# A streaming-encoder block on eight cores: rows scaled on VectorE, g without the shift, pooled sums in blocks of 512, pool_w folded from round 2

## The chip, the cores and the metric

One Trainium2 chip, all 8 cores. Each core computes one of the 8 batch items from the same program; nothing is exchanged between them. The metric is the device time in microseconds of the slowest core, from the kernel's start to its end. Below, TensorE, VectorE, ScalarE, GpSimd and SyncE are the engines (PE, DVE, ACT, POOL and SP in the profile's rows), and "us from the span's start" is the time axis of all rows.

## The reference

One layer, D = 1024, 2048 tokens per batch item, 4 retention heads of 128, chunks of 64, pooling windows 2, 4, 8, 16 for four groups of 128 channels:

```python
def _pool_branch(u, w_group, scale):
    ...
    cs = jnp.cumsum(uf, axis=1)
    for gi, w in enumerate(POOL_WINDOWS):
        cg = cs[..., sl]
        lag = jnp.pad(cg[:, :S - w], ((0, 0), (w, 0), (0, 0)))
        mean = (cg - lag) / jnp.minimum(t, float(w))
        outs.append(mean - uf[..., sl])
    pooled = jnp.stack(outs, axis=2).astype(u.dtype)
    mixed = jnp.einsum('bsgc,gcd->bsgd', pooled, w_group).reshape(B, S, POOL_WIDTH)
    return mixed * scale

def _mixer(h, positions, w_in, b_branch_gate, pool_w, pool_scale,
           w_branch_pool, w_branch_ret, w_out):
    proj = h @ w_in
    u_pool, q, k, v, g_ret, gate_logits = jnp.split(proj, cuts, axis=-1)
    y_pool = _pool_branch(u_pool, pool_w, pool_scale) @ w_branch_pool
    y_ret = _retention_branch(q, k, v, g_ret, positions) @ w_branch_ret
    gates = jax.nn.sigmoid(gate_logits + b_branch_gate).reshape(B, S, N_BRANCHES, D_MODEL)
    merged = gates[:, :, 0] * y_pool + gates[:, :, 1] * y_ret
    return merged @ w_out

def reference(...):
    mod = jax.nn.silu(c) @ ada_w[l] + ada_b[l]
    sh_m, sc_m, gt_m, sh_f, sc_f, gt_f = [m[:, None, :] for m in jnp.split(mod, N_MOD, axis=-1)]
    h = _rmsnorm(x, mix_pre_g[l]) * (1.0 + sc_m) + sh_m
    y = _mixer(h, positions, ...)
    x = x + gt_m * _rmsnorm(y, mix_post_g[l])
    h = _rmsnorm(x, ffn_pre_g[l]) * (1.0 + sc_f) + sh_f
    y = jnp.square(jax.nn.relu(h @ w_ff1[l])) @ w_ff2[l]
    x = x + gt_f * _rmsnorm(y, ffn_post_g[l])
```

_retention_branch rotates q and k by position, multiplies scores by a decay, carries a state over the chunks, normalises each head's output and multiplies it by silu(g_ret).

## The kernel before

Every engine's program is written out by hand, in the order in which it runs; engines meet only at counting semaphores, and a wait holds everything behind it on that engine. The 2048 tokens are 16 tiles t of 128 (NT) and 4 blocks b of 512 (NB). Matmuls are in bf16; weights are f32 in memory and are cast on the way by loads that GpSimd issues (the software queue), 1 MB in bf16 a slab; x, small tables and results move on SyncE's hardware queue.

Stage 1, the rows. SyncE loads x tile t into one of four buffers xr once GpSimd has scaled the tile four before (L294). ScalarE sums its squares (square, L922). GpSimd makes srs = (mean square + eps)^-0.5 with two small operations (power, L384 and L388) and scales the rows, xnb = xr * srs (L403), then loads w_g, w_q, w_k and w_v between tiles. TensorE transposes xnb in eight pieces (x_turn, L597) into PSUM bank 6 or 7. VectorE multiplies by am, the gain times (1 + scale) of the modulation, and writes hT (h_scale, L1145). am needs the ada slabs 2 and 3; TensorE multiplies them with silu(c) (ada_slab, L591) between x_turn(1) and x_turn(2), and mod_evac (L1101) copies the result out. Meanwhile VectorE makes the two angle tables (L1115 to L1128) and ScalarE their sines.

Stage 2, u. For each block four units ch of eight matmuls (L618 in halves for block 0, L633) write bank ch, and ScalarE copies them to ua, f32 [128, 4, 2048] (L938). After each unit of blocks 0 to 2 TensorE transposes one x tile; on ScalarE square(8 to 15) stand behind the copies of units 0 to 7. u is used only in mean minus token, so hT has no shift in it so far.

Stage 3, the shift and g. After the ada slabs 0 and 1 (before the last block of u), VectorE forms sm, the shift, and adds it to hT in place, a block at a time once u has used it (L1161, dve_sh). Then come 16 units of g (L647) in banks 0 to 3, and ScalarE's Silu into sgT (L946). The first two blocks' sgT lie where nothing is in use; the later ones wait for dve_pl, since the trees are there.

Stage 4, pooled sums. Once all of ua is there, the windows are built by doubling over the whole 2048: window 16 on VectorE (treeC, treeD, L1199 and L1200), windows 4 and 8 on GpSimd (treeA, treeB, L429 and L430). The first 16 columns are corrected (L1184), then pooledT = sum / w - ua (L1189; for window 2 it is a plain difference, L1175 and L1177). Then GpSimd loads wbp_r and the next ada slabs, and VectorE scales pool_w (poolws, L1218).

Stage 5, 16 rounds of retention, i = 0 to 15, and three more to drain them. In a round TensorE projects q, k and v of tile i (L653), transposes tile i-1's rotated q and k, makes scores (L671), outputs (L683, L685), the new state (L692), and transposes the normalised output of tile i-3 (back). VectorE does the rotary multiplies (L1230, L1233), the mask, the state (L1250, L1255), the norm's statistics (L1272, L1276) and retoutT; GpSimd adds the rotary halves and computes the norm's power. In some rounds TensorE runs an ada slab for the later stages (ADA_AT), and in rounds 8 to 15 it folds pool_w into w_branch_pool (fold, L707; ScalarE copies it to wbp_s, L1007). wbr_s is loaded to the place of wbp_r, so after all folds, in GpSimd's round 16 (L509).

Stage 6: half_unit(m) makes a gate (L732, ScalarE's Sigmoid to esc, L990) and a branch product (L743, with wbp_s or wbr_s), VectorE multiplies and adds (L1292, L1304), then w_out, and the dense layers. Of half units 0 to 3 the first two stand in round 16, before the transposition of tile 13 and the outputs of tile 15; the last two in rounds 17 and 18. The change touches nothing behind them.

## Time and profile before

| | us |
|---|---|
| runs of the kernel | 979.11 and 1047.27, median 1013.19 |
| the profiled execution | 981.34 |
| its span, slowest core (core 0) | 979.7 |
| spans of the eight cores | 969.7 to 979.7 |
| TensorE matmul busy | 876.6 (89%) |
| VectorE busy | 424.4 (43%) |
| ScalarE busy | 303.5 (31%) |
| GpSimd busy | 228.3 (23%) |

The span runs from a core's first instruction to its last; the execution's time is a little longer. Busy time is an average over stages: TensorE is idle for 103 us of the span, almost all of it in the first 280 us. A row of the timeline gives start, length, engine, line, output<-inputs and, in brackets, how long the engine was idle before and what ended that. Matmul lengths in it contain the pipeline's tail: the next one starts before. The mean granted clock of TensorE is 0.970 of full speed on core 0.

### The profile page before, as it was taken

The numbers are of one execution on the slowest core, as the hardware profiler recorded it, in microseconds if no ns is written. First come the engines' busy times: TensorE is split into PE (matmuls) and PEld (weight loads), VectorE is DVE, ScalarE is ACT, GpSimd is POOL, SyncE is SP. The second block draws the span as 40 slices with busy tenths as digits, with TensorE's granted clock in tenths as the row PEclk, the third lists the DMA queues.
The fourth block names the chain that finished last, engine by engine and source line by source line (L and its number), as shares of the span: only waits on it lengthen the run. The fifth ranks groups of instructions, "written<-read, shape, count | busy, mean of one in ns | idle before, by whom it ended". The sixth has DMA issues, their size and how long they took to land.

```text
span 979.7 us, 13792 instructions; the slowest of 8 cores (969.7 to 979.7 us)
## 1 busy us (share of the span) xinstructions
PE 876.6 (89%) x4834; PEld 422.2 (43%) x4834; DVE 424.4 (43%) x742; ACT 303.5 (31%) x574; POOL 228.3 (23%) x328
## 2 busy tenths in 40 slices
PE   0567969999689999899999996999999999999996
PEld 0433425555344444344444443444444444444442
DVE  3524957777434454355445303333233332343122
ACT  3233225566522223333333302133132332133100
POOL 5885566666410002010111101000110000000000
PEclk9978979999989999999999998999999999999999
DMA  9998039966557427743199933210122001210021
GB/s 178 210 215 149 1 38 162 158 82 87 77 83 152 78 86 137 207 95 99 65 178 210 199 80 129 74 34 1 70 94 95 1 23 65 108 43 1 1 86 65
DMA packets 52595, 95.91 MB, mean 98 GB/s; under 512 B 2720, under 2 KB 34736, under 8 KB 52528
## 3 DMA queue, kind: packets, MB, share of 16 engines
q0 software_dynamic: 37664, 43.13, 31.4%
q1 hardware_dynamic: 14864, 51.91, 15.6%
q8 instruction: 40, 0.66, 0.3%
q14 instruction: 27, 0.22, 0.1%
HBM read 121.36 MB, written 16.79 MB: 141 GB/s over the span
## 4 chain that ended last, share of the span: by engine, by line
PE 74%; DMA 7%; DVE 6%; POOL 6%; issue 5%; ACT 1%; SPq 0%; POOLq 0%; DVEq 0%; ACTq 0%
PE ps L851 23%; PE ps L887 16%; PE ps L732 9%; PE ps L653 8%; PE ps L810 5%; PE ps L743 5%; POOL xnb L403 3%; PE ps L871 3%; PE ps L597 2%; DMA xs<-x1d 2%; DMA stE<-x1d 1%; DMA cf<-cf 1%; POOL srs L388 1%; DMA wbr_s<-w_br 1%; DMA out<-xs 1%
## 5 line engine op out<-in xcount | busy, mean ns | idle before, releaser
L887 PE MATMUL ps<-w,hidden 128*128 128x512 bf16 x896 | 197.7, 382 | 7.1 <-DVE hidden L1398 5.4
L851 PE MATMUL ps<-h2T,w 128*128 128x512 bf16 x768 | 166.2, 379 | 0.0
L384 POOL TENSOR_SCALAR stat<-stat 128x1 f32<-128x1 f32 x48 | 10.2, 213 | 589.0 <-ACT junk L1016 383.1
L887 PEld LDWEIGHTS ps<-w,hidden 128*128 128x128 bf16 x896 | 87.8, 99 | 113.6 <-issue 11.9
L1398 DVE TENSOR_TENSOR hidden<-relu 128x512 bf16<-128x512 f32 x128 | 87.8, 691 | 104.9 <-ACT relu L1074 104.9
L1074 ACT ACTIVATE relu<-ps 128x512 f32<-128x512 f32 x128 | 76.4, 597 | 140.5 <-PE ps L851 127.1
L851 PEld LDWEIGHTS ps<-h2T,w 128*128 128x128 bf16 x768 | 75.1, 98 | 90.6 <-issue 0.5
L1016 ACT ACTIVATE junk<-ps 128x1024 bf16<-128x1024 f32 x32 | 32.7, 1022 | 198.2 <-PE ps L887 126.0
L1357 DVE SCALAR_TENSOR_TENSOR tmp<-ps,stat,coef_f 128x1024 f32<-128x1024 f32 x16 | 20.5, 1283 | 142.1 <-POOL stat L388 142.1
L990 ACT ACTIVATE esc<-ps,cc 128x512 f32<-128x512 f32 x64 | 43.7, 686 | 89.1 <-PE ps L732 89.1
L732 PE MATMUL ps<-hT,gate_sg 128*128 128x512 bf16 x256 | 61.8, 385 | 2.9 <-DVE esc L1292 2.9
L1292 DVE TENSOR_TENSOR esc<-esc,ps 128x512 f32<-128x512 f32 x64 | 42.7, 683 | 44.3 <-PE ps L743 44.3
L732 PE MATMUL ps<-hT,gate 128*128 128x512 bf16 x256 | 60.8, 380 | 0.0
L810 PE MATMUL ps<-wo,mergedT 128*128 128x512 bf16 x256 | 57.9, 379 | 0.0
L851 PE MATMUL ps<-h2T_early,w 128*128 128x512 bf16 x256 | 56.1, 379 | 0.0
L597 PE MATMUL ps<-cb,xnb 128*128 128x128 bf16 x128 | 12.3, 253 | 45.0 <-POOL xnb L403 45.0
L1357 DVE SCALAR_TENSOR_TENSOR tmp<-ps,stat,coef_m 128x1024 f32<-128x1024 f32 x16 | 20.5, 1283 | 65.4 <-POOL stat L388 65.4
L403 POOL TENSOR_SCALAR xnb<-xr,srs 128x1024 bf16<-128x1024 f32 x16 | 47.0, 2939 | 4.5 <-POOL srs L388 4.2
L743 PE MATMUL ps<-retoutT,wbr_s 128*128 128x512 bf16 x128 | 33.7, 387 | 9.8 <-DMA wbr_s<-w_br 9.8
L1361 DVE TENSOR_TENSOR xs<-xs,tmp 128x1024 f32<-128x1024 f32 x32 | 39.2, 1225 | 5.9 <-DVE tmp L1357 5.9
L732 PEld LDWEIGHTS ps<-hT,gate_sg 128*128 128x128 bf16 x256 | 25.2, 99 | 33.8 <-issue 5.0
L647 PE MATMUL ps<-hT,w_g 128*128 128x512 bf16 x128 | 30.6, 404 | 9.6 <-ACT sgT L946 9.6
(174 smaller groups left out, 1069.5 us busy)
## 6 DMA issues: line engine op xcount, KB each, us to landing
w<-w_ff POOLq DMA_DIRECT2D x16, 1024.0 KB, 29.3
xs<-x1d SPq DMA_DIRECT2D x28, 512.0 KB, 4.2
xr<-x SPq DMA_DIRECT2D x16, 512.0 KB, 8.3
xs<-x SPq DMA_DIRECT2D x16, 512.0 KB, 4.1
x1d<-xs SPq DMA_DIRECT2D x16, 512.0 KB, 5.4
out<-xs SPq DMA_DIRECT2D x16, 512.0 KB, 2.9
adaP<-ada_w POOLq DMA_DIRECT2D x4, 1024.0 KB, 35.0
w_u<-ada_w POOLq DMA_DIRECT2D x3, 1024.0 KB, 15.9
```

What stands on the lines that cost most here:

```text
L403: eng.tensor_scalar(out=xnb[t % 4][:], in0=xr[t % 4][:], scalar1=srs[:, t:t + 1], scalar2=None, op0=ALU.mult).then_inc(sem["pool_xn"], 1)
L653: ins = eng.matmul(ps[:, bank, :], lhsT=hT[:, t // 4, k, (t % 4) * 128:(t % 4 + 1) * 128], rhs=w_[:, k, :], start=k == 0, stop=k == 7)
L732: ins = eng.matmul(ps[:, gb, :], lhsT=gates_w[g][a_][:, k, off:off + 128], rhs=hT[:, b, k, :], start=k == 0, stop=k == 7)
L743: ins = eng.matmul(ps[:, rb, :], lhsT=w_[:, j * 2 + a_, off:off + 128], rhs=src[:, b, j, :], start=j == 0, stop=j == 3)
L810: ins = eng.matmul(ps[:, yb + half, :], lhsT=mergedT[:, b % 2, c, tl * 128:(tl + 1) * 128], rhs=wo_slab[half][:, c, :], start=c == 0, stop ...
L851: ins = eng.matmul(ps[:, 4 + f % 2, :], lhsT=w1[s_][:, k, fo:fo + 128], rhs=h_t[:, k, :], start=k == 0, stop=k == 7)
L887: ins = eng.matmul(ps[:, yb + half, :], lhsT=hidden[:, f, tl * 128:(tl + 1) * 128], rhs=w2[s_][:, f % 4, half * 512:(half + 1) * 512], sta ...
L990: eng.activation(out=esc[m % 4][:], in_=ps[:, BANKS[PAIR[m]][0], :], func=AF.Sigmoid, bias=cc[:, CC_BG + g * 8 + dc:CC_BG + g * 8 + dc + 1 ...
L1074: eng.activation(out=relu_sc[min(b, 1)][f % 2][:], in_=ps[:, 4 + f % 2, :], func=AF.Relu).then_inc(sem["act_relu"], 1)
L1292: eng.tensor_tensor(out=esc[m % 4][:], in0=esc[m % 4][:], in1=ps[:, BANKS[PAIR[m]][1], :], op=ALU.mult).then_inc(sem["dve_e"], 1)
L1357: eng.scalar_tensor_tensor(out=tmp[:], in0=ps2(bank), scalar=stat[:, c0 + 2:c0 + 3], in1=coef[:], op0=ALU.mult, op1=ALU.mult).then_inc(sem ...
L1398: eng.tensor_tensor(out=hidden[:, f, :], in0=relu_sc[min(b, 1)][f % 2][:], in1=relu_sc[min(b, 1)][f % 2][:], op=ALU.mult).then_inc(sem["dv ...
```

## The change

1. x has eight buffers xr instead of four; cf, cb and pos are loaded right behind the first tile; tile 6 is asked for only when the second ada slab (l_a1) has landed, tile 8 and later when VectorE has scaled the tile eight before.
2. The scaling xnb = xr * srs moves from GpSimd to VectorE (xn_scale): tiles 0 and 1 between the two angle tables, 2 and 3 after them, tile t+4 right behind h_scale(t). GpSimd keeps the two small operations per tile, and issues w_g, then the ada slab 0 at the start, ada slab 1 after tile 3, w_q, w_k, w_v after tiles 6, 9 and 12.
3. TensorE turns tiles 2 to 5 ahead of u, and one more after each of u's first ten units; block 0 of u is no longer in halves.
4. g is computed from hT without the shift, in seven banks (GB), and its share of the shift, w_g^T sm, is a [128, 4] column gb: 32 matmuls of two columns from smb, the bf16 copy of sm. Silu adds it as its bias. The ada slabs 0 and 1 come after the first four units of g. VectorE adds the shift to hT only after g has used a block: blocks 0 to 2 before the first rotary, block 3 in round 1.
5. Pooled sums are made on VectorE alone, by blocks of 512 columns with 14 columns from the block before, for the windows 4, 8 and 16 in one instruction. Block 0 comes before sm, block 1 before gb, block 2 and 3 around the first shift. The scaling of pool_w moves to round 1.
6. Folding takes place in rounds 2 to 9, and wbr_s is loaded in GpSimd's round 11.

```diff
-        xr = [at(f"xr{i}", (14 + 4 * i) * KB, [128, D], F32) for i in range(4)]
+        xr = [at(f"xr{i}", (14, 18, 22, 26, 6, 10, 54, 58)[i] * KB, [128, D], F32) for i in range(8)]
...
-        FOLD_AT = {8: 0, 9: 1, 10: 2, 11: 3, 12: 4, 13: 5, 14: 6, 15: 7}
+        FOLD_AT = {2 + n: n for n in range(8)}
+        GB = (0, 1, 2, 3, 4, 6, 7, 0, 1, 2, 3, 4, 6, 7, 3, 4)
...
             for t in range(NT):
-                if t >= 4:
-                    q.wait_ge(sem["pool_xn"], t - 3)
...
+                if t == 6:
+                    q.wait_ge(sem["l_a1"], 16)
+                if t >= 8:
+                    q.wait_ge(sem["dve_xnb"], t - 7)
...
-                eng.tensor_scalar(out=xnb[t % 4][:], in0=xr[t % 4][:], scalar1=srs[:, t:t + 1], scalar2=None,
-                                  op0=ALU.mult).then_inc(sem["pool_xn"], 1)
...
-                if i == 16:
+                if i == 11:
                     q.wait_ge(sem["pe_fold"], 8)
                     eng.dma_start(out=wbr_s[:].rearrange("p (c a) n -> p c (a n)", a=2),
...
             def x_turn(t):
-                q.wait_ge(sem["pool_xn"], t + 1)
+                q.wait_ge(sem["dve_xnb"], t + 1)
                 if t >= 2:
                     q.wait_ge(sem["dve_hT"], t - 1)
...
-                    eng.activation(out=sgT[b][:, h, :], in_=ps[:, h, :], func=AF.Silu).then_inc(sem["act_g"], 1)
+                    q.wait_ge(sem["dve_gb"], 1)
+                    eng.activation(out=sgT[b][:, h, :], in_=ps[:, GB[4 * b + h], :], func=AF.Silu,
+                                   bias=gb[:, h:h + 1]).then_inc(sem["act_g"], 1)
...
+            def xn_scale(t):
+                q.wait_ge(sem["pool_rs"], t + 1)
+                q.wait_ge(sem[f"xl{t % 8}"], 16 * (t // 8 + 1))
+                if t >= 4:
+                    q.wait_ge(sem["pe_hT"], t - 3)
+                eng.tensor_scalar(out=xnb[t % 4][:], in0=xr[t % 8][:], scalar1=srs[:, t:t + 1], scalar2=None,
+                                  op0=ALU.mult).then_inc(sem["dve_xnb"], 1)
...
             for t in range(NT):
                 h_scale(t)
+                if t + 4 < NT:
+                    xn_scale(t + 4)
...
+            def pool_block(b):
+                c = b * 512
+                q.wait_ge(sem["act_u"], 4 * b + 4)
...
+                    eng.tensor_tensor(out=pooledT[:, b, 0, :], in0=ua[:, 0, c - 1:c + 511], in1=ua[:, 0, c:c + 512],
+                                      op=ALU.subtract)
+                    eng.tensor_tensor(out=treeA[:], in0=ua[:, 1:4, c - TL:c + 512], in1=ua[:, 1:4, c - TL - 1:c + 511],
+                                      op=ALU.add).then_inc(sem["dve_tree"], 1)
...
+                add_shifted(treeB, treeA, 0, 3, 2, 2, b == 0)
+                pl_final(b, 1, treeB)
+                add_shifted(treeA, treeB, 1, 2, 6, 4, b == 0)
+                pl_final(b, 2, treeA)
+                add_shifted(treeB, treeA, 2, 1, TL, 8, b == 0)
+                pl_final(b, 3, treeB).then_inc(sem["dve_pl"], 1)
+
+            def shift(b):
+                q.wait_ge(sem["pe_g"], 4 * b + 4)
+                for k in range(8):
+                    ins = eng.tensor_scalar(out=hT[:, b, k, :], in0=hT[:, b, k, :], scalar1=sm[:, k:k + 1], scalar2=None,
+                                            op0=ALU.add)
+                ins.then_inc(sem["dve_sh"], 1)
+
+            pool_block(0)
...
+            for j in range(2):
+                eng.tensor_copy(out=smb[:, :, j], in_=sm[:]).then_inc(sem["dve_smb"], 1)
+            pool_block(1)
+            q.wait_ge(sem["pe_gb"], 1)
+            eng.tensor_copy(out=gb[:], in_=ps[:, 5, 256:264].rearrange("p (k two) -> p k two", two=2)[:, :, 0]
+                            ).then_inc(sem["dve_gb"], 1)
+            pool_block(2)
+            shift(0)
+            pool_block(3)
+            shift(1)
+            shift(2)
```

add_shifted(dst, src, ...) writes dst = src + src moved by 1, 2, 4 or 8 columns for the groups that still need it; pl_final multiplies by 1/w and subtracts ua.

VectorE at the start of the transposed tiles, before (modsb, am: the modulation; hT: the transposed, scaled rows) and then now:

```order
L1101 COPY modsb<-ps 128x4 x2
L1136 SCALAR_TENSOR_TENSOR am<-modsb,cc 128x8
L1139 TENSOR_TENSOR am<-am,cc 128x8
L1145 TENSOR_TENSOR hT<-ps,am 128x8x128 x16
L1101 COPY modsb<-ps 128x4 x2
L1155 TENSOR_TENSOR sm<-modsb,cc 128x8
L1161 TENSOR_SCALAR hT<-hT,sm 128x512 x32
```

```order
L1084 COPY modsb<-ps 128x4 x2
L1134 SCALAR_TENSOR_TENSOR am<-modsb,cc 128x8
L1137 TENSOR_TENSOR am<-am,cc 128x8
L1143 TENSOR_TENSOR hT<-ps,am 128x8x128
L1100 TENSOR_SCALAR xnb_87<-xr_83,srs 128x1024
L1143 TENSOR_TENSOR hT<-ps,am 128x8x128
L1100 TENSOR_SCALAR xnb_88<-xr_84,srs 128x1024
L1143 TENSOR_TENSOR hT<-ps,am 128x8x128
L1100 TENSOR_SCALAR xnb_89<-xr_85,srs 128x1024
L1143 TENSOR_TENSOR hT<-ps,am 128x8x128
```

A scaling of a later tile now stands behind every hT, and the 32 additions of the shift are gone from this place.

TensorE from the last transposition of x to the first rounds, before and then now (adaP: ada slabs 0 and 1; w_u, w_g, w_q: projections u, g, q):

```order
L597 MATMUL ps<-cb,xnb_83 128x128 x8
L633 MATMUL ps<-hT,w_u 128x512 x8
L597 MATMUL ps<-cb,xnb_84 128x128 x8
L591 MATMUL ps<-scb,adaP_164 128x2 x32
L591 MATMUL ps<-scb,adaP_165 128x2 x32
L633 MATMUL ps<-hT,w_u 128x512 x32
L647 MATMUL ps<-hT,w_g 128x512 x128
L653 MATMUL ps<-w_q,hT 128x512 x8
L653 MATMUL ps<-w_k,hT 128x512 x8
L653 MATMUL ps<-w_v,hT 128x512 x8
```

```order
L587 MATMUL ps<-hT,w_u 128x512 x8
L574 MATMUL ps<-cb,xnb_90 128x128 x8
L587 MATMUL ps<-hT,w_u 128x512 x48
L599 MATMUL ps<-hT,w_g 128x512 x32
L568 MATMUL ps<-scb,adaP_168 128x2 x32
L568 MATMUL ps<-scb,adaP_169 128x2 x32
L599 MATMUL ps<-hT,w_g 128x512 x24
L629 MATMUL ps<-smb,w_g 128x2 x32
L599 MATMUL ps<-hT,w_g 128x512 x72
L637 MATMUL ps<-w_q,hT 128x512 x8
L637 MATMUL ps<-w_k,hT 128x512 x8
L637 MATMUL ps<-w_v,hT 128x512 x8
```

The last tile is turned six units of u before its end instead of four; the ada slabs moved from before the last four units of u to behind four units of g; the 32 narrow matmuls of smb stand after seven units of g.

VectorE now, from sm to gb (treeA, treeB: the block's sums; smb, gb: the shift's bf16 copy and g's bias); before, the additions of the shift, then the sums over 2048 columns stood here:

```order
L1084 COPY modsb<-ps 128x4 x2
L1215 TENSOR_TENSOR sm<-modsb,cc 128x8
L1218 CAST smb<-sm 128x8 x2
L1190 TENSOR_TENSOR pooledT<-ua 128x512
L1192 TENSOR_TENSOR treeA<-ua 128x1578
L1159 TENSOR_TENSOR treeB<-treeA 128x3x524
L1174 SCALAR_TENSOR_TENSOR pooledT<-treeB,ua 128x512
L1159 TENSOR_TENSOR treeA<-treeB 128x2x520
L1174 SCALAR_TENSOR_TENSOR pooledT<-treeA,ua 128x512
L1159 TENSOR_TENSOR treeB<-treeA 128x512
L1174 SCALAR_TENSOR_TENSOR pooledT<-treeB,ua 128x512
L1221 COPY gb<-ps 128x4
```

One block of pooled sums stands between smb, which TensorE needs, and gb, which ScalarE's Silu needs.

## Rows read from the trace of the kernel before

**Rows 1.** First line of the page.
```profile
span 979.7 us, 13792 instructions; the slowest of 8 cores (969.7 to 979.7 us)
```

**Rows 2.** Sums of waits, 0 to 145 us: line, releaser, total us, times, longest.
```profile
PE ps L597 <- POOL xnb L403: 45.0, 12, 20.9
...
ACT sgT L946 <- DVE pooledT L1189: 15.1, 1, 15.1
```

**Rows 3.** Groups by line and form, 0 to 145 us: busy, mean ns, idle before.
```profile
L1177 DVE TENSOR_TENSOR pooledT<-ua 128x512 bf16<-128x512 f32 x3 | 5.3, 1812 | 0.0
...
L1200 DVE TENSOR_TENSOR treeC<-ua 128x2047 f32<-128x2047 f32 x1 | 2.3, 2275 | 0.0
```

**Rows 4.** Transfers and the timeline of the start: start us, us, engine, line.
```profile
q0 software_dynamic: 37664, 43.13, 31.4%
q1 hardware_dynamic: 14864, 51.91, 15.6%
...
xr<-x SPq DMA_DIRECT2D x16, 512.0 KB, 8.3
...
w_u<-w_in POOLq DMA_DIRECT2D x1, 1024.0 KB, 32.7
...
3.51 0.90 POOL L392 DMA_DIRECT2D w_u<-w_in  x1
...
17.31 1.06 ACT L922 ACTIVATE junk<-xr 128x1024 bf16<-128x1024 f32 x1 [4.80 <-DMA xr<-x]
...
19.61 1.06 ACT L922 ACTIVATE junk<-xr 128x1024 bf16<-128x1024 f32 x1 [1.15 <-DMA xr<-x]
...
28.57 0.99 PE L591 MATMUL ps<-scb,adaP 128*128 128x2 bf16 x32 [0.36 <-DMA adaP<-ada_w]
...
31.14 2.36 DVE L1145 TENSOR_TENSOR hT<-ps,am 128x1024 bf16<-128x1024 bf16 x2 [0.17 <-DVE am L1139]
```

**Rows 5.** Timeline, 68 to 140 us, end of x and g.
```profile
68.34 0.61 PE L597 MATMUL ps<-cb,xnb 128*128 128x128 bf16 x8 [1.11 <-POOL xnb L403]
...
72.47 0.61 PE L597 MATMUL ps<-cb,xnb 128*128 128x128 bf16 x8 [1.80 <-POOL xnb L403]
...
73.19 1.23 DVE L1145 TENSOR_TENSOR hT<-ps,am 128x1024 bf16<-128x1024 bf16 x1 [2.91 <-PE ps L597]
...
74.67 3.38 PE L633 MATMUL ps<-hT,w_u 128*128 128x512 bf16 x8 [1.59 <-DVE hT L1145]
...
92.05 6.39 DVE L1161 TENSOR_SCALAR hT<-hT,sm 128x512 bf16<-128x512 bf16 x24 [0.24 <-DVE sm L1155]
...
99.80 20.88 PE L647 MATMUL ps<-hT,w_g 128*128 128x512 bf16 x96
100.06 0.60 ACT L938 ACTIVATE ua<-ps 128x512 f32<-128x512 f32 x1 [1.13 <-PE ps L633]
...
130.32 9.74 PE L647 MATMUL ps<-hT,w_g 128*128 128x512 bf16 x32 [9.64 <-ACT sgT L946]
```

**Rows 6.** Timeline, 594 to 598 us, square, power and scaling of a later tile.
```profile
594.97 1.06 ACT L1020 ACTIVATE xn<-xs 128x1024 bf16<-128x1024 f32 x1 [8.25 <-DMA xs<-x1d]
...
597.27 0.75 DVE L1366 TENSOR_SCALAR xn<-xs,stat 128x1024 bf16<-128x1024 f32 x1 [7.13 <-POOL stat L388]
```

**Rows 7.** Timeline, 142 to 158 us, first rounds of retention.
```profile
142.48 0.68 DVE L1230 TENSOR_TENSOR mq<-ps,cos_t 128x512 f32<-128x512 f32 x1
...
151.64 0.69 DVE L1250 COPY Rst<-ps 128x512 f32<-128x512 f32 x1 [0.22 <-PE ps L692]
...
157.43 0.22 PE L683 MATMUL ps<-vt,sTm 128*128 128x128 bf16 x1
```

**Rows 8.** Timeline, 261 to 281 us, end of the rounds.
```profile
263.27 1.26 ACT L990 ACTIVATE esc<-ps,cc 128x512 f32<-128x512 f32 x2
...
271.50 1.86 PE L743 MATMUL ps<-retoutT,wbr_s 128*128 128x512 bf16 x4 [9.84 <-DMA wbr_s<-w_br]
...
280.06 0.38 PE L597 MATMUL ps<-cb,onb 128*128 128x128 bf16 x4 [1.95 <-ACT onb L966]
```

More of the change, by code:

```diff
@@ L136, in build @@
         scb = take("scb", [128, 8, 2], BF16, 32)
+        smb = take("smb", [128, 8, 2], BF16, 32)
+        gb = take("gb", [128, 4], F32, 16)
         ssq = take("ssq", [128, NT], F32, 64)
@@ L638, in pe_program @@
[L638 to L649 removed]
+                    u_unit(b, ch)
@@ L651, in proj @@
+            ins.then_inc(sem["pe_gb"], 1)
+            for n in range(7, 16):
+                g_unit(n)
             def proj(w_, t, bank):
```

265 lines of the change are left out of this document (111 added, 154 removed).

## The prediction

> **What bounds the kernel now.** I read the page's first line, then the sums of waits of the first 145 us, then the timeline of three places: the start, the hand-over to the retention rounds, and the end of these rounds. The profiled execution took 981.34 us, its slowest core's span is 979.7 us [rows 1], so 1.6 us lie around the span. The median of the runs shown, 1013.19, is the mean of 979.11 and 1047.27; the profiled execution stands with the lower one, and my sum starts from it, so it forecasts an execution of that kind. Differences of 2% are about what a measurement of this kernel can tell from none.
>
> The change touches nothing behind 281 us. What it can move lies before. (a) Until 90 us TensorE waits 45.0 us in 12 pieces for the scaled rows xnb that GpSimd makes [rows 2], one each 4.13 us or more (72.47 - 68.34 [rows 5]); u ends and g begins at 99.80 [rows 5]. (b) In g TensorE stands 9.64 us behind a Silu [rows 5], which had waited 15.1 us for the pooled sums on VectorE [rows 2]; the first rotary multiply starts at 142.48 [rows 7]. (c) After the rounds it stands 9.84 us for wbr_s [rows 8].
>
> **Scaling on VectorE.** GpSimd loses 16 scalings. The same form on VectorE takes 0.75 us, and from the start of the square to the start of the scaling there are 597.27 - 594.97 = 2.30 us over ScalarE, GpSimd's power and back [rows 6]. So VectorE gains 16 x 0.75 = 12 us in a stretch where it mostly waits. What is late next? First the start of u. One more x tile (1.5 us: 15.6% of 979.7 us for 51.91 MB, times 0.524 MB [rows 4]) goes ahead of the second ada slab, which releases TensorE at 28.57 now [rows 4]: 30.1. The factor am and the first hT follow 2.6 us later (31.14 - 28.57): 32.7. Tile 6 is asked for only now, at 30.2, and lands after some 8.3 us [rows 4]: 38.5; plus 2.30 it is scaled from 40.8 on, and hT of tile 3, behind it in VectorE's queue, is done 0.75 + 1.22 us later, 42.8. A tile's transpositions at the low clock (twice 0.5) and u begins at 44. w_u lands at 3.51 + 32.7 = 36.2 now [rows 4], 7.7 us after the slab ahead of it; with x tiles beside it I take 42 (ends 38 and 49, the second below), so it does not decide.
>
> Then the tiles. A unit of u takes 1.74 us (20.88 / 12 for the same shape) and 3.38 at the lower of the two clocks (1.2 instead of 2.4 GHz), a tile's eight transpositions 0.61, of which 0.45 before the next unit starts [rows 5]. But square 8+m stands on ScalarE behind the copy of u unit m, and the transposition of tile 6+n waits for hT of tile 4+n, which VectorE runs behind the scaling of tile 7+n. So from the end of unit n-1 to the transposition after unit n there are: 0.26 to the copy (99.80 to 100.06) and 0.60 for it [rows 5], 2.30 [rows 6], 0.67 for the scaling's pitch, 1.22 for hT and 0.25 to TensorE (72.47 + 0.72 = 73.19, + 1.23, then 74.67 [rows 5]): 5.3. With 0.45 + 1.74 for the transposition and the unit, two tiles take 7.5 us, 3.75 each. That is only a little under the pace that GpSimd sets now: 72.47 - 68.34 = 4.13 [rows 5], a little more where it also issues a load. The first unit, at the low clock, ends at 47.4; the odd turns then come at 52.7, 60.2, 67.7 and 75.2, the tenth at 81.4, and six units more end at 81.9 + 10.4 = 92.3. The unit at 74.67 ran at the low clock behind 1.6 us of idle time [rows 5], and idle stretches of that length stay; I add 1.65 for each of two more such units. u ends at 95.5 (ends 85 and 101) instead of 99.8: 4.3 us.
>
> **g without the shift, bias, sums by blocks.** The first four units of g follow (6.95), then two ada slabs (0.9 each, 0.99 at the start [rows 4]): they end at P = 104.2. VectorE has finished block 0 by then (hT of tile 15 at about 84, and some 10 us for the block with its first columns apart) and stands idle. After P its order is fixed: copies and smb 1.1; block 1; gb 0.25; block 2; shift 0; block 3; shifts 1 and 2; rotary. An f32 pass of two inputs costs 0.15 + 1.04 ns an element (2275 ns for 2047, 0.68 us for 512 [rows 3, 7]). A block has passes of 512, 1578, 1572, 512, 1040, 512, 512 and 512: 5 x 0.61 + 1.80 + 1.79 + 1.24, with some 0.1 at each of four own waits: 8.35. A shift has eight of 266 ns (6.39 / 24 [rows 5]): 2.13. Sum: 1.1 + 3 x 8.35 + 0.25 + 3 x 2.13 + 0.1 = 32.9. The rotary starts at P + 32.9 = 137.1, against 142.48: 5.4 us earlier.
>
> TensorE is not the later one there. It does three units (5.2) and the 32 narrow matmuls (0.9) and waits at P + 6.2 for a bank whose Silu needs gb: P + 1.1 + 8.35 + 0.25 + 0.6 and the hops, P + 10.5. The stall of 4.3 us is new and may drop the granted clock, as the stall of 9.64 us did (9.74 us for the 32 matmuls behind it that take 6.95 [rows 5]). Nine units of 1.74 bring it to P + 26.1, or P + 29 at the low clock; q0 ends at P + 30.8 at the latest, still ahead of 32.9. Whatever VectorE gains over my sum beyond two to five us goes to TensorE, and nothing more is won.
>
> **Shift 3 and poolws in round 1.** Eight of 266 ns, and the four of poolws, a quarter as wide, for which I take 0.18 each: 2.85 us on VectorE between the k rotary of round 1 and Rst, which starts at 151.64 now after 0.22 idle [rows 7]. Behind it wait the norm's statistics, GpSimd's four small operations, ScalarE's four normalisations, and the matmul at 157.43, which follows its predecessor at once today. So 2.6 us show, and nothing after takes them back, as TensorE is full in the rounds; 0.5 more for a low clock at their start. Folding from round 2 moves eight single matmuls and eight copies of 0.60 to other rounds, no more, and the issue on GpSimd in round 11 has nothing urgent behind it.
>
> **wbr_s in round 11 instead of 16.** The load then has 35 us. The wait of 9.84 goes, and the low clock behind it (1.86 us for four matmuls [rows 8] instead of 0.87, half of 1.74; some 1.9 with the short ones behind, an estimate). Next late is ScalarE: its first two Sigmoids start at 263.27 [rows 8] whatever wbr_s does, the first ends at 263.97, VectorE's multiply at 264.75, and TensorE would be there at 271.50 - 9.84 + 0.9 and 0.9 for its short ones, 263.5: a new wait of 1.3. Net 10.4 us (ends 4 and 12).
>
> **The sum.** 5.4 - 2.6 - 0.5 + 10.4 = 12.7 us; 981.3 - 12.7 = 968.6, and I say 968.
>
> **Two rules weighed.** x tiles 2 and 3 landed 2.3 us apart (17.31, 19.61) with weights queued beside them, though a tile alone is 1.54 us of work [rows 4]. The Trainium skill (DMA: Bandwidth & Descriptors, section Queues, rings and completion order) says that each DMA engine takes turns between the rows it has work for, a packet from each. By that rule the saving is 5 us smaller, which is rival 2; that the trace agrees is not certain, as the rule would give 2.8 us between tiles.
> The 512-wide subtractions took 1812 ns each instead of 0.69 beside GpSimd's tree adds [rows 3]. The Trainium skill (SBUF — State Buffer, section Who interferes with whom) says that GpSimd and VectorE share a port pair that one holds for a whole instruction; by that rule the new blocks run at their own speed, since GpSimd has no long operation left there.
>
> **Rivals.**
> 1. The u stage runs at TensorE's own pace. For it: 2.2 us a tile is all the matmuls need, and x lands every 2.3. Against: the order of ScalarE and VectorE above. u then ends at 47.4 + 9 x 2.2 + 0.45 + 10.4 + 3 for the clock = 81, 14 us earlier: 954. Chance 0.14.
> 2. w_u is starved by the x tiles, of which eight buffers now keep several queued. A tile is 14864 x 0.524 / 51.91 = 150 packets, a 1.05 MB slab 917; alone they take 1.54 us and 31.4% of 979.7 us x 1.05 / 43.13 = 7.5 us [rows 4]. If the queues alternate packet by packet, 150 packets of w_u move per tile and it needs 6.1 x (1.54 + 150 x 7.5 / 917) = 17 us: it lands at 30.1 + 2 + 17 = 49 instead of 42. For it the 2.3 us between tiles; against it that a tile with one behind it needs 8 us to land. u starts 5 us later: 973. Chance 0.14.
> 3. The transfer was hidden anyway: without wbr_s the last norm (statistics, power, ScalarE, the transposition at 280.06 [rows 8]) holds TensorE. 4 us instead of 10.4: 975. For it: that transposition waited for ScalarE; against: it had itself stood behind wbr_s. Chance 0.12.
> 4. Slower. VectorE becomes the bound: its blocks in f32 with rows shifted by one to eight elements, beside the DMA issues of GpSimd and the table of f32, run at the rate of the disturbed subtractions, 1812 instead of 690 ns. Three blocks then take 25 x 2.6 = 65 us instead of 25: +40, 1008. The saving is gone from a factor of 1.5 on (12.7 of 25 us), 2% are lost from 2.3 on. Only the GpSimd adds explain the old 1812, and they go: 0.05.
> The forecast keeps 0.55, its own range is 960 to 977.
>
> **Numbers.** Below 961.7 (2%) lie rival 1 and a tenth of the rest: 0.25. Above 1001 only rival 4: 0.05. Within 2%: 0.70. The range 951 to 983 leaves out rival 4, the far side of rival 1 and sums of rivals 2 and 3.
>
> **What would show it.** Right: transpositions of x about 3.75 us apart in pairs; g beginning near 95; the first rotary near 137 with VectorE without a gap for 33 us before it; a TensorE wait of about 4 us for the Silu in g; VectorE passes of 1578 at 1.8 us; one late round at its start; no wait for wbr_s, and 1 to 2 us for the first multiply. Wrong: u units following each other in 2.2 us, a TensorE wait for w_u at 44 to 49, g ending later than VectorE's last shift, or a wait of several us at the last norm.

## The result, and the profile after

The changed kernel takes 0.9869 of the time of the kernel before, 95% interval [0.9842, 0.9895]: 1.3% faster, within the 2% that the forecast called no change. Its median is 967.91 us (forecast 968.0, range 951 to 983). Some executions of nearly every kernel here have one die or both at a lower TensorE clock and are longer; they are left out of the ratios, which for e3 leaves two executions, and in e3's profiled execution cores 4 and 5 are such, so that its row in the table below is the mean of the other six. The profiled execution of the changed kernel has a span of 964.0 us where the one before has 979.7 [rows 1].

Two rows of the view of cores, after (span and mean granted TensorE clock of each):

```profile
core 1: 955.8 us, clock 0.987
...
core 5: 964.0 us, clock 0.985
```

These are the shortest and the longest. The mean of all eight is 961.1 us; for the kernel before it is 973.8. So the mean core gained 12.7 us, the slowest one 15.7. Where it gained is read from three starts of matmuls on every core (a line's view gives the first and the last start of its instructions). Means over the eight cores, in us:

| kernel | first w_q (start of the rounds) | last w_v (end of the rounds) | last matmul of gates and branches | mean span |
|---|---|---|---|---|
| before | 139.2 | 253.4 | 477.8 | 973.8 |
| after | 128.1 | 248.4 | 465.2 | 961.1 |

The rounds start 11.1 us earlier, 6.1 of that are given back within them, and 7.6 are won between their end and the end of the gates. Behind the gates nothing changes: from there to the end of the span it is 496.0 us before and 495.9 after. That stretch, which no edit here touches, takes 494.5 to 497.5 us in the means of the twelve kernels, so up to 3 us between the mean spans of two kernels can be scatter of the single executions; the three starts are the firmer figures. Some 2 us of the 6.1 are only a wait put elsewhere: the first w_q now stands 4.5 us ahead of the first rotary multiply in the profiled core (128.84, 133.35), 2.6 before. Every projection matmul runs at the full clock (379 ns at most), so only waits can lengthen the rounds; w_v's row, after:

```profile
L637 PE MATMUL ps<-w_v,hT x128: 376/379/379, 132.3 to 248.9; 128*128 128x512 bf16 x128
```

TensorE's waits in the first 300 us, after (total, times, longest), the larger ones; they answer to those of before [rows 2]:

```profile
PE ps L574 <- DVE hT L1143: 20.7, 10, 5.4
PE ps L574 <- DVE xnb L1100: 19.3, 1, 19.3
...
PE ps L599 <- ACT sgT L928: 4.3, 1, 4.3
PE ps L657 <- ACT qkT L941: 2.4, 1, 2.4
PE ps L574 <- POOL krot L436: 2.0, 2, 1.2
PE ps L669 <- ACT onb L949: 1.2, 2, 1.1
```

Of the 45.0 us for GpSimd's scaled rows 20.9 were the wait for the first row of all, which is now 19.3 for VectorE's; the other 24.1 are gone, and so is the wait for wbr_s. What is late next is hT, 20.7 us: 9.4 in the four transpositions ahead of u, 11.3 in u. The timeline of u on TensorE shows the pairs (a transposition, a unit behind it):

```profile
52.74 0.61 PE L574 MATMUL ps<-cb,xnb 128*128 128x128 bf16 x8 [2.81 <-DVE hT L1143]
60.41 0.61 PE L574 MATMUL ps<-cb,xnb 128*128 128x128 bf16 x8 [3.17 <-DVE hT L1143]
60.86 3.22 PE L587 MATMUL ps<-hT,w_u 128*128 128x512 bf16 x8
69.05 0.61 PE L574 MATMUL ps<-cb,xnb 128*128 128x128 bf16 x8 [2.45 <-DVE hT L1143]
76.36 0.61 PE L574 MATMUL ps<-cb,xnb 128*128 128x128 bf16 x8 [2.43 <-DVE hT L1143]
81.07 0.61 PE L574 MATMUL ps<-cb,xnb 128*128 128x128 bf16 x8
91.88 7.07 PE L599 MATMUL ps<-hT,w_g 128*128 128x512 bf16 x32
```

Two tiles take 7.67, 8.64 and 7.31 us; g begins at 91.88 instead of 99.80 [rows 5]. VectorE then has its chain, of which these are the corners (timeline, VectorE):

```profile
100.63 0.23 DVE L1084 COPY modsb<-ps 128x4 f32<-128x4 f32 x2 [8.25 <-PE ps L568]
118.17 2.18 DVE L1206 TENSOR_SCALAR hT<-hT,sm 128x512 bf16<-128x512 bf16 x8
133.35 0.68 DVE L1236 TENSOR_TENSOR mq<-ps,cos_t 128x512 f32<-128x512 f32 x1
```

It had stood idle for 8.25 us before the first of them, and stands for no other engine behind it. The first rotary multiply comes at 133.35 instead of 142.48 [rows 7].

Round 1 of the retention, the rows where the start's gain shrinks:

```profile
142.06 3.45 DVE L1206 TENSOR_SCALAR hT<-hT,sm 128x512 bf16<-128x512 bf16 x8
142.28 0.73 POOL L435 TENSOR_TENSOR krot<-mk 128x256 bf16<-128x256 f32 x1 [2.61 <-DVE mk L1239]
145.43 0.73 DVE L1332 TENSOR_SCALAR poolws<-poolw,cc 128x128 bf16<-128x128 bf16 x4
146.08 0.68 DVE L1256 COPY Rst<-ps 128x512 f32<-128x512 f32 x1
146.85 0.63 ACT L935 ACTIVATE Sbf<-Rst 128x512 bf16<-128x512 f32 x1 [3.81 <-DVE Rst L1256]
147.39 1.01 ACT L941 ACTIVATE qkT<-ps 128x1024 bf16<-128x1024 bf16 x1
148.54 0.38 PE L657 MATMUL ps<-qkT 128*128 128x128 bf16 x4 [2.39 <-ACT qkT L941]
```

Shift 3 and poolws hold Rst; ScalarE stands 3.81 us for Rst with the copy of qkT behind it, so the scores wait 2.39, and the outputs 1.05 more. In all TensorE waits 6.7 us from the rounds' start to its first gate (2.4, 2.0, 1.2, 0.6 and 0.5) where it waited 1.6 before (1.0 for krot, 0.6 for mq).

At the end of the rounds the branch matmul of unit 1 follows its gate at once, and ScalarE and VectorE are late:

```profile
256.31 1.03 PE L729 MATMUL ps<-retoutT,wbr_s 128*128 128x512 bf16 x4
259.75 1.89 PE L718 MATMUL ps<-hT,gate 128*128 128x512 bf16 x8 [1.13 <-DVE esc L1298]
264.74 0.38 PE L574 MATMUL ps<-cb,onb 128*128 128x128 bf16 x4 [2.24 <-ACT onb L949]
264.96 2.54 PE L718 MATMUL ps<-hT,gate 128*128 128x512 bf16 x8
```

The last transposition of onb comes 15.3 us earlier than at 280.06 [rows 8], in two different cores. The unit behind it runs at the low clock here (2.54 for a gate of 1.89), but of the eight cores only 4 and 5 show that (one core before); in the other six it takes 1.89. So what the part is worth is read from means over the cores, stage by stage (A: first gate matmul to the last transposition of onb; B: from there to the second gate behind it; C: from there to the last matmul of gates and branches), in us:

| kernel | wait for wbr_s | A | B | C | TensorE's wait for esc in C |
|---|---|---|---|---|---|
| before | 8.9 (7.3 to 9.8) | 22.1 | 3.2 | 196.1 | 0.9 |
| after | none | 13.0 | 3.5 | 197.4 | 1.9 |
| e1, wbr_s late | 8.8 (7.3 to 9.9) | 22.1 | 3.1 | 196.8 | 1.2 |
| e2, folds and wbr_s alone | none | 13.0 | 3.3 | 196.6 | 1.4 |

A is 9.2 us shorter, and B and C give 1.5 of it back. Most of that is in C, far behind the rounds, in a stage that the forecast took to be untouched. There, on six of eight cores (four before), TensorE stands once for esc, up to 3.8 us. These rows, after, are of core 2:

```profile
384.18 1.06 ACT L1003 ACTIVATE xn<-stE 128x1024 bf16<-128x1024 f32 x1 [11.33 <-DMA stE<-x1d]
387.97 2.41 PE L718 MATMUL ps<-hT,gate_sg 128*128 128x512 bf16 x8 [3.81 <-DVE esc L1298]
```

ScalarE stands 11.33 us for a row of x1d that is read back from memory, with the Sigmoids behind it in its queue. In C single cores take 194.9 to 199.3 us before and 194.9 to 200.4 after, so with one execution of each the 1.3 us between the means may be scatter; no run settles it.

### The profile page after: what moved, and what is told of

It reads as the page before. It is cut to its first block, busy times and chain, and to the rows that moved or that the text cites. A ratio compares the mean times of both kernels' runs of the same rounds, so it can differ in the third digit from the quotient of the medians.

```text
span 964.0 us, 13790 instructions; the slowest of 8 cores (955.8 to 964.0 us)
## 1 busy us (share of the span) xinstructions
PE 870.6 (90%) x4834; PEld 417.4 (43%) x4834; DVE 437.3 (45%) x782; ACT 304.8 (32%) x574; POOL 160.8 (17%) x302
## 3 DMA queue, kind: packets, MB, share of 16 engines
q1 hardware_dynamic: 14864, 51.91, 15.7%
## 4 chain that ended last, share of the span: by engine, by line
PE 78%; DVE 8%; DMA 6%; issue 3%; ACT 2%; POOL 2%; DVEq 0%; POOLq 0%; ACTq 0%; SPq 0%
PE ps L834 23%; PE ps L870 17%; PE ps L718 11%; PE ps L637 6%; PE ps L793 6%; PE ps L729 5%; DMA adaP<-ada_w 3%; PE ps L854 3%; PE ps L587 2%; PE ps L574 2%; DMA xs<-x1d 1%; DVE hT L1206 1%; DMA xr<-x 1%; DMA out<-xs 1%; PE ps L568 1%
## 5 line engine op out<-in xcount | busy, mean ns | idle before, releaser
L388 POOL TENSOR_SCALAR stat<-stat 128x1 f32<-128x1 f32 x48 | 10.4, 216 | 586.3 <-ACT junk L999 378.5
L574 PE MATMUL ps<-cb,xnb 128*128 128x128 bf16 x128 | 12.4, 257 | 39.9 <-DVE hT L1143 20.7
L834 PEld LDWEIGHTS ps<-h2T_early,w 128*128 128x128 bf16 x256 | 24.9, 98 | 30.5 <-issue 1.2
L793 PEld LDWEIGHTS ps<-wo,mergedT 128*128 128x128 bf16 x256 | 25.0, 98 | 30.2
L718 PEld LDWEIGHTS ps<-hT,gate 128*128 128x128 bf16 x256 | 24.9, 98 | 30.3 <-issue 1.6
## 6 DMA issues: line engine op xcount, KB each, us to landing
xr<-x SPq DMA_DIRECT2D x16, 512.0 KB, 15.7
```

Source lines behind the costliest of these rows:

```text
L718: ins = eng.matmul(ps[:, gb, :], lhsT=gates_w[g][a_][:, k, off:off + 128], rhs=hT[:, b, k, :], start=k == 0, stop=k == 7)
L793: ins = eng.matmul(ps[:, yb + half, :], lhsT=mergedT[:, b % 2, c, tl * 128:(tl + 1) * 128], rhs=wo_slab[half][:, c, :], start=c == 0, stop ...
L834: ins = eng.matmul(ps[:, 4 + f % 2, :], lhsT=w1[s_][:, k, fo:fo + 128], rhs=h_t[:, k, :], start=k == 0, stop=k == 7)
```

## Experiments

Ten kernels. Ratios are to the kernel before; the three starts are means over eight cores as above, in us.

| run | ratio [95%] | first w_q | last w_v | end of gates | mean span |
|---|---|---|---|---|---|
| e1, wbr_s late | 0.9932 [0.9906, 0.9957] | 127.3 | 248.3 | 473.1 | 968.3 |
| e2, folds and wbr_s alone | 0.9920 [0.9893, 0.9947] | 138.8 | 253.5 | 469.2 | 966.7 |
| e3, squares ahead | 0.9735 [0.9702, 0.9768] | 115.6 | 236.1 | 451.3 | 947.0 |
| e4, block 1 ahead | 0.9817 [0.9792, 0.9843] | 122.4 | 245.7 | 461.4 | 955.9 |
| e5, scaling on GpSimd | 0.9910 [0.9881, 0.9939] | 133.4 | 254.9 | 471.1 | 968.5 |
| e6, shift 3 spread | 0.9831 [0.9804, 0.9857] | 127.4 | 245.3 | 461.7 | 958.1 |
| e7, no gate at tile 6 | 0.9890 [0.9858, 0.9921] | 133.0 | 253.4 | 469.8 | 966.0 |
| e8, combined | 0.9646 [0.9618, 0.9674] | 110.2 | 227.8 | 444.2 | 940.7 |
| e9, block 1 ahead and 2 split | 0.9760 [0.9747, 0.9773] | 122.5 | 241.0 | 457.4 | 954.4 |
| e10, combined, shifts re-placed | 0.9635 [0.9616, 0.9654] | 109.8 | 225.6 | 442.1 | 938.4 |

The rows below are of each run's slowest core, for e3 of core 1.

### e1: the load of wbr_s back at round 16

```
-                if i == 11:
+                if i == 16:
                     q.wait_ge(sem["pe_fold"], 8)
                     eng.dma_start(out=wbr_s[:]...
```

> The changed kernel with one thing put back: the transfer of wbr_s is issued at round 16, as before, while the folds stay early. My account (the transfer was on the path at the end of the rounds): TensorE waits for wbr_s again in the last half-unit of the prologue, some 9 to 10 us (9.84 in the kernel before, nothing in the changed one), the last back() turn comes at about 275 instead of 264.74, the span is 9 to 11 us longer than the changed kernel's 964.0 (about 974), and the ratio to the kernel before is about 0.997 where the changed one has 0.987. Rival (the transfer was hidden anyway, and the rounds are shorter for another reason): the wait is under 4 us and the span at most 4 us longer.

```profile
265.23 1.87 PE L729 MATMUL ps<-retoutT,wbr_s 128*128 128x512 bf16 x4 [9.88 <-DMA wbr_s<-w_br]
```

The wait is back, 9.88 us on this core, and on TensorE's path; the rival (under 4) falls. But the gates end only 7.9 us later (473.1 against 465.2), and the mean span is 7.2 longer, not 9 to 11. The account's 9.84 was the wait of the slowest core; over the cores it is 8.8, and stage A is 9.1 us longer, since with the wait in place the 1.13 for esc vanishes and the one for onb shrinks (1.26 on this core), while short matmuls behind it run at the low clock. B and C take 1.0 of that back. The ratio, 0.9932, is 0.6% above the changed kernel's; I had expected 1%.

### e2: that part alone, in the kernel before

```
-        FOLD_AT = {8: 0, 9: 1, 10: 2, 11: 3, 12: 4, 13: 5, 14: 6, 15: 7}
+        FOLD_AT = {2 + n: n for n in range(8)}
...
-                    if i == 8:
+                    if i == 2:
                         q.wait_ge(sem["act_g"], 16)
...
-                if i == 16:
+                if i == 11:
                     q.wait_ge(sem["pe_fold"], 8)
```

> The kernel before with this part alone: folds in rounds 2 to 9, wbr_s issued at round 11. My account: the start of the rounds stays where it was (first rotary pass near 142.5), the wait of 9.84 for wbr_s is gone, and in its place stands about 1.1 us for ScalarE's esc; the gate of unit 0 begins near where it did; net 8.5 to 10.5 us off the span of 979.7 (about 970), ratio 0.990 to 0.992. If this part brings less than 4 us alone, the two parts of the change only work together, as the rival 'hidden anyway' would have it.

```profile
263.64 1.89 PE L732 MATMUL ps<-hT,gate 128*128 128x512 bf16 x8 [1.13 <-DVE esc L1292]
```

The wait for wbr_s is gone, with 1.13 for esc in its place as expected. The rounds start where they did (138.8 against 139.2), the gates end 8.6 us earlier, the mean span is 7.1 shorter. That is a little under the 8.5 to 10.5 expected; the ratio, 0.9920, is at the upper end of its range. The part is worth 7 to 9 us with the rest of the change and without it, and the rest alone, which is e1, 5.5 (973.8 - 968.3): with the 7.1 of e2 that is the 12.7 of both within 0.1, and at the end of the gates it is 4.7 and 8.6 against 12.6. So they add up within a us.

### e3: ScalarE's squares two ahead of the copies

```
-            for t in range(4, 8):
+            for t in range(4, 10):
                 square(t)
...
-                    if b < 2:
-                        square(8 + 4 * b + ch)
+                    if 4 * b + ch + 10 < NT:
+                        square(4 * b + ch + 10)
```

> The changed kernel with ScalarE's order altered: the squares of tiles 8 and 9 stand ahead of the first copy of u, and after the copy of unit m comes the square of tile 10+m instead of 8+m. My account (the loop over two tiles, in which a tile's square waits behind a copy that waits for a u-unit, sets the pace of u at 7.3 to 8.6 us for two units instead of 5.0): TensorE's 20.7 us of waits for hT fall to under 10, g begins at 83 to 87 instead of 91.88, VectorE's block 0 starts 5 to 8 us earlier, the first rotary pass is at 126 to 129 instead of 133.35, and the span falls 4 to 7 us. Rival A (the x tiles' transfers set the pace, 15.7 us from issue to landing each): ScalarE waits for x in place of TensorE for hT, g begins at 89 or later, the span changes by less than 2. Rival B (the gain of u is lost again at the adaP slab 1, which is late): g's second part waits for adaP and the rotary stays within 2 us of 133.35.

```profile
46.96 0.61 PE L574 MATMUL ps<-cb,xnb 128*128 128x128 bf16 x8
49.13 0.61 PE L574 MATMUL ps<-cb,xnb 128*128 128x128 bf16 x8
60.45 0.61 PE L574 MATMUL ps<-cb,xnb 128*128 128x128 bf16 x8 [0.27 <-DVE hT L1143]
77.78 2.54 PE L599 MATMUL ps<-hT,w_g 128*128 128x512 bf16 x11
```

The loop was the bound: with two more squares ahead the units follow each other in 2.2 us, TensorE's own pace, and g begins at 77.78, 14.1 us earlier. I had expected 5 to 9, and a span 4 to 7 us shorter: the mechanism is as I had it, the size twice too small. An x tile takes 15.7 us (median) from issue to landing in the changed kernel, and ScalarE waits for x here, 29.8 us in 14 waits where it was 22.3 in 6, but TensorE's wait for hT in the loop is down to 0.27. The first rotary is at 119.26 (126 to 129 expected), the ratio 0.9735. Rivals A and B fall. This is rival 1 of the prediction (u at TensorE's pace, 14 us earlier, 954), brought about by the order of one engine: 0.9735 of some 980 is 954.

### e4 and e9: trailing-sum blocks into VectorE's idle time

e4:

```
             pool_block(0)
+            pool_block(1)
             q.wait_ge(sem["pe_ada"], 4)
...
-            pool_block(1)
             q.wait_ge(sem["pe_gb"], 1)
```

> The changed kernel with VectorE's trailing-sum block 1 moved ahead of the wait for the ada slabs 0 and 1, into the 8.25 us in which VectorE stood idle there. My account (a chain of 32.9 us of VectorE work behind P, the end of those slabs, sets the first rotary pass, and TensorE's 4.32 us of waiting for the gate bias is on TensorE's side alone): modsb is copied at about 101, gb at about 102 instead of 109.74, the wait of 4.32 is gone, TensorE's g and first projections then bound the start instead of VectorE: w_q's first projection at 122 to 124.5 instead of 128.84, first rotary pass at 125 to 127 instead of 133.35, span 5 to 8 us shorter. Rival (the time is given back in the rounds, where shift(3) and the state copy behind Rst hold the scores): the rotary pass comes 7 us earlier but the fourth w_q less than 4 us earlier than 152.59, and the span falls less than 3.

```profile
106.33 0.16 DVE L1221 COPY gb<-ps 128x4 f32<-128x4 f32 x1 [5.11 <-PE ps L629]
129.97 0.68 DVE L1236 TENSOR_TENSOR mq<-ps,cos_t 128x512 f32<-128x512 f32 x1
131.39 2.30 PE L637 MATMUL ps<-w_q,hT 128*128 128x512 bf16 x8 [3.09 <-DVE mq L1239]
```

Half a miss. The wait of 4.32 is 1.20, and g's last 72 matmuls take 15.70 us instead of 18.18: no low clock behind the shorter wait. But the 8.25 us of idle time became 5.11: the bias matmuls stand behind three g-units on TensorE, which I had overlooked. The rotary moved by 3.4, to 129.97 and not to 125 to 127, and the second w_q waits 3.09. The mean span fell by 5.2, the low end of 5 to 8. e9 adds the missing step, the first passes of block 2 ahead of the copy of gb:

```
+            pool_block(2, 0)
             q.wait_ge(sem["pe_gb"], 1)
             eng.tensor_copy(out=gb[:]...
...
-            pool_block(2)
+            pool_block(2, 1)
             shift(0)
```

> Run e4 with one more step: the first three passes of trailing-sum block 2 stand ahead of the copy of gb, in the 5.11 us in which VectorE of e4 waited for the bias matmuls, which stand behind three g-units on TensorE. ScalarE's squares and the shifts stay as in the changed kernel. My account (that wait is why e4 began its rotary passes at 129.97 and not at 126): gb is copied at about 106.3 with under 1 us of idle time, 19.4 us of VectorE work (rest of block 2, shift 0, block 3, shifts 1 and 2) follow it, first rotary pass at 125.5 to 126.5, TensorE's wait for mq at the second w_q under 0.6 instead of 3.09, span 3 to 4 us below e4's, ratio to the kernel before 0.977 to 0.980. Rival (the rounds give it back: VectorE has no slack in them): ratio 0.981 or above.

```profile
106.23 0.16 DVE L1228 COPY gb<-ps 128x4 f32<-128x4 f32 x1 [0.91 <-PE ps L629]
125.38 0.68 DVE L1243 TENSOR_TENSOR mq<-ps,cos_t 128x512 f32<-128x512 f32 x1
```

The rotary is 4.6 us earlier than in e4, the last w_v 4.7 (241.0), the gates end 4.0 earlier, and the ratio is 0.9760, a little below the range given. The mean span is only 1.5 shorter than e4's, not 3 to 4; the missing 2.5 lie behind the gates, in the stretch whose scatter is told above. First w_q stands at 122.4 and 122.5: it was VectorE alone that held the rounds there.

### e5: the scaling back on GpSimd

```
             def xn_scale(t):
+                return
...
                 power(ssq[:, t:t + 1], sme[:, t:t + 1], srs[:, t:t + 1], "pool_rs")
+                ...
+                eng.tensor_scalar(out=xnb[t % 4][:], in0=xr[t % 8][:], scalar1=srs[:, t:t + 1], scalar2=None,
+                                  op0=ALU.mult).then_inc(sem["dve_xnb"], 1)
```

> The changed kernel with the scaling of the x tiles back on GpSimd (2.85 us each there, 0.75 on VectorE), all else as changed, the eight buffers for x too. My account: each of the two tiles of a turn of the loop now ends 2.1 us later or, for the second, 2.1 to 4.2 us later, so two units of u take 9.6 to 11.7 us instead of 7.3 to 8.6; g begins at 100 to 110 instead of 91.88, and since VectorE stands idle ahead of the ada slabs, nothing covers it: the first rotary pass moves to 142 to 152 and the span grows by 8 to 16 us over 964.0, to the time of the kernel before or beyond. Rival (the x transfers or ScalarE set the pace of the loop and the place of the scaling doesn't matter): g begins before 95 and the span is within 3 of 964.0.

```profile
PE ps L580 <- POOL xnb L407: 42.1, 13, 12.9
L605 PE MATMUL ps<-hT,w_g x128: 376/379/634, 97.5 to 133.9; 128*128 128x512 bf16 x128
```

Transpositions start at 55.90, 60.03, 65.06, 69.20 and 73.34, so a tile takes 4.13 us, 5.03 where GpSimd also issues a load. That is GpSimd's own rate, as in the kernel before [rows 5], and not my chain with 2.1 or 4.2 added to it; g begins at 97.5, below the 100 to 110 expected, the rotary is at 138.96, below 142 to 152, and the mean span is 7.4 longer, below 8 to 16. The direction holds: the scaling on VectorE is worth 5 to 7 us of the changed kernel's gain (5.3 at the first w_q, 5.9 at the end of the gates, 7.4 in the span), and it shows in full at the rotary, 5.6 us. By subtraction 3.5 of the rotary's 9.1 are left for g without the shift and the sums by blocks; no run takes that apart.

### e6: shift 3 in pieces

```
+                if 5 <= i <= 8:
+                    shift(3, 2 * i - 10, 2 * i - 8)
                 if i == 1:
-                    shift(3)
```

> The changed kernel with the shift of block 3 in four pieces of two instructions, in rounds 5 to 8, instead of all eight in round 1. My account (the 3.45 us shift stands ahead of Rst, which holds ScalarE's Sbf, behind which qkT and the scores wait): Rst comes 3.4 us earlier in round 1, TensorE's wait of 2.39 for qkT falls under 1, the fourth w_q comes 2 to 3.5 us earlier than 152.59 for the same rotary start, the pieces (0.5 us each) are covered by VectorE's idle time in the rounds, span 2 to 3.5 us shorter, ratio to the kernel before 0.983 to 0.985. Rival (VectorE bounds the rounds, whatever stands in which): the fourth w_q is earlier, but the pieces give it back by round 15, span within 1 of the changed kernel's.

```profile
141.88 1.72 DVE L1334 TENSOR_SCALAR poolws<-poolw,cc 128x128 bf16<-128x128 bf16 x4
143.52 0.68 DVE L1257 COPY Rst<-ps 128x512 f32<-128x512 f32 x1
```

The wait of 2.39 for qkT is gone. Rst comes 2.6 us earlier, not 3.4: it is poolws that stands beside GpSimd's adds now, and takes 1.72 us instead of 0.73. The rounds take 117.9 us (245.3 - 127.4) instead of 120.3 and the gates end 3.5 us earlier, of which 0.7 was there at the start. The rival (all given back) falls.

### e7: tile 6 of x issued without waiting for slab 1

```
-                if t == 6:
-                    q.wait_ge(sem["l_a1"], 16)
```

> The changed kernel without the wait of SyncE's queue ahead of tile 6 of x (all eight first tiles are issued at once). In the changed kernel tile 6 lands at 38.97 and its square, power and scaling end 42.1, so that the first unit of u begins at 44.17. If the x tiles starve the weights (my second rival), the slab a3 lands 2 us or more later than 29.96 and w_u later than 39.8, up to where the first unit waits for w_u. If the transfers share as before, tile 6 lands by 36, u begins at 41 to 43, the slabs move by under 2 us, and the first rotary pass is 1 to 3 us earlier. My account is the second; span 0 to 3 us shorter.

```profile
39.48 0.99 PE L566 MATMUL ps<-scb,adaP 128*128 128x2 bf16 x32 [16.20 <-DMA adaP<-ada_w]
49.08 3.62 PE L585 MATMUL ps<-hT,w_u 128*128 128x512 bf16 x8
```

My account falls. The ada slab comes at 39.48 instead of 29.96, the first unit at 49.08 instead of 44.17, and the first w_q 4.9 us later. The one wait held back more than tiles 6 and 7: with it gone SyncE goes on to tiles 8 to 11 as soon as VectorE has scaled tiles 0 to 3, so by 28 us 12 tiles are issued, where the changed kernel has issued 6. x tiles do starve the weights; the semaphore wait ahead of tile 6 is what keeps that off this kernel. The section on the hardware has the packets.

### e8 and e10: the reorderings together

e3, e9's order, and the shifts of blocks 1 to 3 cut into pieces of two or three instructions in rounds 0 to 10 (e8); e10 puts shift 1 and six of the eight instructions of shift 2 back ahead of the rounds, into idle time. The placing of e10, against the changed kernel:

```
             pool_block(3)
             shift(1)
-            shift(2)
+            shift(2, 0, 6)
...
+            SPREAD = {4: (2, 6, 8), 5: (3, 0, 2), 6: (3, 2, 4), 7: (3, 4, 6), 8: (3, 6, 8)}
```

> The changed kernel with three reorderings at once: ScalarE's squares two ahead (run e3), VectorE's trailing-sum block 1 ahead of the ada slabs and the first three passes of block 2 ahead of the copy of gb (run e4 left VectorE idle 5.11 us there), and the shifts of blocks 1, 2 and 3 in pieces in rounds 0 to 10 instead of ahead of round 0 and in round 1. My account: from the end of the slabs 0 and 1 at about 86.4 (as in e3) TensorE has 24 + 72 matmuls of g and the gate bias, 22 us, and then w_q: first w_q at 108 to 110, first rotary pass at 110 to 112 instead of 119.3, no 4.3 us wait and no low clock after it, and the round-1 wait for qkT under 1; span 8 to 12 us below e3's (about 940), ratio to the kernel before 0.960 to 0.966. Rival (the rounds, which have little slack on VectorE, give back what the shifts cost in them, or a slab of weights that now lands too late stops TensorE): the start is as early but the ratio is 0.970 or above.

> Run e8 with the shifts placed otherwise: shift 1 and six of the eight instructions of shift 2 stand ahead of the rounds, in the 4.09 us in which VectorE of e8 waited for w_q's first product; the last two of shift 2 in round 4 and shift 3 in pairs in rounds 5 to 8. My account: the first rotary pass stays within 0.5 us of e8's 112.63, TensorE's waits in the first rounds shrink, the last w_v comes 1 to 2.5 us earlier than e8's, ratio 0.962 to 0.964 where e8 has 0.9646. Rival (the pieces in the rounds cost e8 nothing, as they stood in idle time there too): no difference.

```profile
112.63 0.69 DVE L1242 TENSOR_TENSOR mq<-ps,cos_t 128x512 f32<-128x512 f32 x1 [4.09 <-PE ps L637]
```

That row is e8's: the rounds are released by TensorE now, with VectorE 4.09 us early. e8 stands at 0.9646, inside 0.960 to 0.966. Its starts are a little late (first w_q 110.2, rotary 112.63, where 108 to 110 and 110 to 112 were expected), and its mean span is 6.3 us below e3's, not 8 to 12. e10's rotary is at 112.51, its last w_v 2.2 us earlier than e8's and its end of the gates 2.1, its ratio 0.9635, as expected. The intervals of the two overlap, so the times alone don't part them. Both beat the changed kernel by over 2%.

## Why the prediction held, step by step

**Start of u.** Forecast: slab at 30.1, tile 6 at 38.5, hT of tile 3 done 42.8, u at 44, w_u landed at 42. Measured: 29.96, 38.97, 43.21, 44.17, and w_u at 39.8. Rival 2 (w_u at 49) did not occur, and e7 shows how near it was. Its rule held, packet for packet (below); what it had wrong is when x stands beside w_u. x's queue moved one packet between 30 and 34 us, as tile 6 was only just issued, and in that time 616 packets went through on the weights' queue, where w_u has 917. The prediction's doubt about the rule (2.8 us a tile against 2.3) was not justified.

**The loop over two tiles.** Forecast 7.5 us a pair, turns at 52.7, 60.2, 67.7, 75.2, the tenth at 81.4. Measured 52.74, 60.41, 69.05, 76.36, 81.07. e3 shows the mechanism: one change of ScalarE's order removes it whole. Rival 1 was right about what TensorE needs and wrong about what this kernel lets it have.

**A term that missed: two more units at the low clock, 3.3 us.** One came (60.86, 3.22 us), inside the loop, where the next pair's wait took part of it up (8.64 instead of 7.5). The six units at the end ran at 1.73 each. So u ended at 91.88, not 95.5, and everything up to the rotary came 3.7 us early: P at 100.5 instead of 104.2, the rotary at 133.35 instead of 137.1.

**VectorE's chain behind P.** Forecast 32.9, measured 32.85 (133.35 - 100.5); the passes took 1.80, 1.23 and 0.69. (A block's terms as the prediction lists them add up to 8.28 and not 8.35; measured are 8.35, from 101.39 to 109.74.) The stall in g was 4.32 (4.3), with the low clock behind it: 72 matmuls of g in 18.18 us, against 15.70 in e4. As forecast, neither reached the end, since VectorE was the later. Rival 4 found nothing: no pass was disturbed.

**Shift 3 and poolws in round 1: forecast 2.6 + 0.5, measured 3.9** (last w_v minus rotary: 115.6 in the profiled core, 111.6 before). Two terms were too small. Shift 3 took 3.45 us, not 2.13, as it ran beside GpSimd's adds; and it held the scores through ScalarE's queue (Rst, Sbf, qkT), a path that I did not name. e6 gives 2.4 us of the rounds back, though there poolws takes 1.72.

**wbr_s: forecast 10.4, measured 7.6 at the end of the gates (e1: 7.9, e2: 8.6).** In the two profiled cores it was 10.1 at the transposition of onb: 15.3 less the 5.2 by which the core's unit 0 was early (251.77 against 256.96). But over the eight cores stage A gained 9.2: the forecast took the wait of the slowest core, 9.84, for all of them, and their mean is 8.9. It had no term for anything behind stage A, where 1.5 us went: 0.3 in B and 1.3 in C, of which 1.0 is the longer wait for esc. "The change touches nothing behind 281 us" holds for the program's text, not for when its transfers and waits fall. Rival 3 is out by e1 and e2.

That the total came within a us is luck in the sizes: the errors cancel, 3.7 us better up to the rotary, 0.8 worse in round 1, 2.8 worse behind the rounds.

## What to carry to other kernels

When a slow producer is taken out of a loop, write down the loop that remains, with every queue that an item passes through: here a square stood behind a copy that waited for the last matmul, and in e3 a look-ahead of two more on ScalarE was worth as much as the whole change. Put work that nobody needs yet into idle time that a wait leaves, not ahead of a value that three engines pass on (Rst here). And count a removed stall on the mean core and by what is late behind it: a wait of 9.84 us on the slowest core was 8.9 on the mean one and worth 7 to 9.
